# Expert up weights in two 4 MB transfers, and a reordered second-block projection

### What is the reference?

```python
def expert_block(args):                     # first block, for each expert e
    e, tok, g = args
    xb = hf[tok]
    gu = xb @ w1[e] + b1[e]
    gate = jnp.minimum(gu[:, :D_FF], SWIGLU_LIMIT)
    up = jnp.clip(gu[:, D_FF:], -SWIGLU_LIMIT, SWIGLU_LIMIT)
    act = (up + 1.0) * gate * jax.nn.sigmoid(SWIGLU_ALPHA * gate)
    return (act @ w2[e] + b2[e]) * g[:, None]
...
cols = u @ w_in[i]                          # second block
a_cols = cols[..., :A_COLS]                 # q, k, v, z of the attention branch
b_cols = cols[..., A_COLS:A_COLS + RW_COLS] # r, k, v, z and two low-rank inputs
...
cols = cols + (prev - cols) * mu            # in _rwkv7_time_mix, on b_cols
w_log = -jax.nn.softplus(-(w0 + jnp.tanh(wd) @ w_up)) - 0.5
decay = jnp.exp(-jnp.exp(w_log))
a = jax.nn.sigmoid(a0 + ad @ a_up)
kk = heads(k * k_k)
kk = kk / jnp.maximum(jnp.linalg.norm(kk, axis=-1, keepdims=True), 1e-12)
k = k * (1.0 + (a - 1.0) * k_a)
```

### Which lines change?

The up weights of an expert come in two transfers of 4 MB instead of four of 2 MB; a partition then receives four rows of w1 in a row (32 KB) instead of two (16 KB). A 4 MB transfer is issued when both pairs that it overwrites are free, and TensorE waits for it once for two of its four steps. The order of the first loads differs. The bias b1 lies on 64 partitions instead of 32, its second half on partitions 32 to 63, and the selector likewise. In the second block the r and k units come first, then v and z; the low-rank products stand between units of v and z, the q and k units of the attention branch follow, and the head sums stand in the stretch after that; element-wise work is spread between the weight splits, and some of it goes from GpSimd to VectorE. Filler products (stay_busy) are moved. The diff is cut to its core.

```diff
@@ the loads of the experts
-            def up_rows(e, j):
-                return w1[bass.ds(e, 1), 256 * j:256 * j + 256, :].rearrange("a (p i) n -> p (a i n)", i=2)
+            def up_rows(e, c):
+                return w1[bass.ds(e, 1), 512 * c:512 * c + 512, :].rearrange("a (p i) n -> p (a i n)", i=4)
...
-            sp.dma_start(b1_all, b1).then_inc(s_b1_loaded, 16)
-            sp.wait_ge(s_ring_used, C_OUT)
-            load_pair(0, 0, 2)
+            for b in range(2):
+                sp.dma_start(b1_all[N_EXP * b:N_EXP * b + N_EXP, :], b1[:, D * b:D * b + D]).then_inc(s_b1_loaded, 16)
             sp.wait_ge(s_o_done, 4)
-            for j in range(2):
-                load_pair(1, 1, j)
-            for j in range(2):
-                sp.wait_ge(s_w_rest, NPRE - PRE_SLOTS + 2 * j + 2)
-                load_pair(0, 0, j)
+            load_up(1, 1, 0)
+            sp.wait_ge(s_w_rest, NPRE)
+            load_up(0, 0, 0)
             sp.wait_ge(s_ring_used, NPRE)
-            for j in range(3, PER):
-                load_pair(0, 0, j)
+            load_up(0, 0, 1)
+            for j in range(4, PER):
+                load_down(0, 0, j)
...
-                for j in range(skip, PER):
+                for c in range(skip, 2):
+                    sp.wait_ge(s_ring_used, t * (PER * TURN) + (NPRE + PER * u + 2 * c + 1 - PAIRS + 1))
+                    load_up(e, u, c)
+                for j in range(4, PER):
                     sp.wait_ge(s_ring_used, t * (PER * TURN) + (NPRE + PER * u + j - PAIRS + 1))
-                    load_pair(e, u, j)
+                    load_down(e, u, j)
@@ the experts on TensorE
-                        mm(PS[CAP * c:CAP * c + CAP, 2 + b, :], e_sel[0:N_EXP, :],
-                           b1_all[:, D * b + 512 * c:D * b + 512 * c + 512], start=True, stop=False)
+                        es = slice(N_EXP * b, N_EXP * b + N_EXP)
+                        mm(PS[CAP * c:CAP * c + CAP, 2 + b, :], e_sel[es, :], b1_all[es, 512 * c:512 * c + 512],
+                           start=True, stop=False)
...
-                    p, n = pair_of_expert(u, j)
-                    pe.wait_ge(s_pair_loaded[p], pair_turn(t, p, n))
+                    if j % 2 == 0:
+                        p, n = pair_of_expert(u, j)
+                        pe.wait_ge(s_pair_loaded[p], pair_turn(t, p, n))
                     up(j, p).then_inc(s_ring_used, 1)
@@ the second block on TensorE
+            stay_busy(0, 8)
...
-            stay_busy(0, 18)
+            stay_busy(0, 17)
...
             for k in range(KT):
-                for half in range(2):
...
-                        unit_T(U_RW + 2 * k + half, k, 4 * half).then_inc(s_ring_used, 1)
-
-            pe.wait_ge(s_tanh_ready, 1)
-            pe.wait_ge(s_rw_mix, 1)
-            stay_busy(0, 4)
-            pe.wait_ge(s_rw_mix, 2)
...
-            pe.wait_ge(s_rw_mix, 8)
+                unit_T(U_RW + k, k, 0).then_inc(s_ring_used, 1)
+            pe.wait_ge(s_lora_evac, 1)
             for k in range(KT):
-                unit_T(U_QK + k, k, 4).then_inc(s_ring_used, 1)
+                unit_T(U_RW + 8 + k, k, 4).then_inc(s_ring_used, 1)
+                if k == 4:
+                    pe.wait_ge(s_tanh_ready, 1)
+                    pe.wait_ge(s_rw_mix, 4)
...
+                    t.then_inc(s_wl_done, 1)
             pe.wait_ge(s_wl_sig, 8)
...
+            for k in range(KT):
+                unit_T(U_QK + k, k, 0).then_inc(s_ring_used, 1)
...
+                if k == 1:
+                    head_sums()
@@ GpSimd (the same products are made on VectorE after the change)
-            pool.wait_ge(s_rw_mix, 4)
-            step(tt(tk(kk, S), tk(rw_k, S), Pn("k_k_2", 4, S), ALU.mult))
-            tt(kk_sq, kk, kk, ALU.mult).then_inc(s_kk_sq, 1)
...
-            gate_rest(U_GA, U_GB + 1)
+            pool.wait_ge(s_w_rest, NPRE + U_GA + 1)
+            gate_rest(U_GA + 1, U_GB + 1)
```

More of the change, by code:

```diff
@@ L202, in two_blocks @@
         b2_all, gT = buf(2, 0, 1024), buf(2, 1024, 1280)
-        b1_all = cst[0:N_EXP, C_AT["chunk_reset"][0]:C_AT["inv_count"][1]]
+        b1_all = C("inv_count")
         e_sel = buf(5, 896, 960)
@@ L425, in two_blocks @@
         POST = ([wi2[:, R0 + 2048:G0].rearrange("(a p) n -> p a n", p=128)]
-                + [rows_of(wi2[:, R0:R0 + 2048], k) for k in range(8)]
-                + [rows_of(wi2[:, c:c + 1024], k, 2) for c in (A0, A0 + 1024, G0, G0 + 1024) for k in (0, 2, 4, 6)]
+                + [rows_of(wi2[:, c:c + 1024], k, 2) for c in (R0, R0 + 1024, A0, A0 + 1024, G0, G0 + 1024)
+                   for k in (0, 2, 4, 6)]
                 + [rows_of(a["p_a_2"][0], k, 2) for k in (0, 2)] + [rows_of(a["w_ple_up_2"][0], 0, 2)]
@@ L449, in two_blocks, with up_slots, signals_a_turn @@
         s_pair_loaded = [s_slot_loaded[i] for i in (0, 2, 4, 6, 8, 10, 5)] + [s_pair7_loaded]
-        PAIR_LOADS = PER * N_EXP // PAIRS
         assert PER * TURN % PAIRS == 0 and N_EXP % TURN == 0
+        def up_slots(p):
+            if p >= PER:
+                return big[:, 2 * SLOT * (p - 3):2 * SLOT * (p - 1)]
+            return ring[:, 2 * SLOT * p:2 * SLOT * (p + 2)]
+        TURN_LOADS = [(u, j) for u in range(TURN) for j in (0, 2, 4, 5)]
         def pair_of_expert(u, j):
-            r = PER * u + j
-            return r % PAIRS, r // PAIRS
+            p = (PER * u + j) % PAIRS
+            return p, sum((PER * v + i) % PAIRS == p for v, i in TURN_LOADS[:TURN_LOADS.index((u, j))])
+        def signals_a_turn(p):
+            return sum((PER * v + i) % PAIRS == p for v, i in TURN_LOADS)
         def pre_loads(sl):
@@ L552, in _ @@
+            load_expert(0, 1, 1)
             for u in range(2, TURN):
@@ L564, in _ @@
                     sp.wait_ge(s_ov_sc, e * (N_BLK - 1) + 1)
-                    for j in range(PER):
-                        sp.dma_start(pair_slots(j), up_rows(e, j) if j < 4 else down_rows(e, j)).then_inc(s_ov_loaded, 16)
+                    for c in range(2):
+                        sp.dma_start(up_slots(2 * c), up_rows(e, c)).then_inc(s_ov_loaded, 16)
+                    for j in range(4, PER):
+                        sp.dma_start(pair_slots(j), down_rows(e, j)).then_inc(s_ov_loaded, 16)
                 sp.wait_ge(s_ov_sc, N_EXP * (N_BLK - 1) + 1)
@@ L897, in turn_x @@
             def turn_x():
-                for b in range(4):
-                    lo = 256 * (b // 2) + b % 2
-                    t = transpose(PS[:, 3, 128 * b:128 * b + 128], x_e[:, lo:lo + 255:2], ident)
+                for i in range(4):
+                    t = transpose(PS[:, 3, 128 * i:128 * i + 128], x_e[:, i:512:4], ident)
                 return t
@@ L907, in up_bias @@
                     for b in range(2):
-                        mm(PS[CAP * c:CAP * c + CAP, 2 + b, :], e_sel[0:N_EXP, :],
-                           b1_all[:, D * b + 512 * c:D * b + 512 * c + 512], start=True, stop=False)
+                        es = slice(N_EXP * b, N_EXP * b + N_EXP)
+                        mm(PS[CAP * c:CAP * c + CAP, 2 + b, :], e_sel[es, :], b1_all[es, 512 * c:512 * c + 512],
+                           start=True, stop=False)
             def up(j, p):
-                w = tk(pair_slots(p), 2 * D)
-                for i in range(2):
+                w = tk(up_slots(p), 2 * D)
+                for i in range(2 * (j % 2), 2 * (j % 2) + 2):
                     for b in range(2):
                         for c in range(2):
-                            t = mm(PS[CAP * c:CAP * c + CAP, 2 + b, :], xT_e[:, 2 * (j % 2) + i, j // 2, :],
-                                   w[:, i, D * b + 512 * c:D * b + 512 * c + 512], start=False, stop=j == 3 and i == 1)
+                            t = mm(PS[CAP * c:CAP * c + CAP, 2 + b, :], xT_e[:, i, j // 2, :],
+                                   w[:, i, D * b + 512 * c:D * b + 512 * c + 512], start=False, stop=j == 3 and i == 3)
                 return t
@@ L1000, in expert_products @@
                     down(n, p).then_inc(s_ring_used, 1)
-            pe.wait_ge(s_b1_loaded, 16)
+            pe.wait_ge(s_b1_loaded, 32)
             for u in range(TURN):
@@ L1027, in _ @@
                         for j in range(4):
-                            t = up(j, j)
+                            t = up(j, 2 * (j // 2))
                         t.then_inc(s_ov_up, 1)
@@ L1115, in _ @@
-            pe.wait_ge(s_rw_mix, 8)
-            for k in range(KT):
-                unit_T(U_QK + k, k, 4).then_inc(s_ring_used, 1)
-            pe.wait_ge(s_wl_sig, 8)
[L1120 to L1126, removed]
@@ L1127, in _ @@
-            t.then_inc(s_head_sums, 1)
+                unit_T(U_RW + k, k, 0).then_inc(s_ring_used, 1)
+            pe.wait_ge(s_lora_evac, 1)
+            for k in range(KT):
+                unit_T(U_RW + 8 + k, k, 4).then_inc(s_ring_used, 1)
+                if k == 4:
+                    pe.wait_ge(s_tanh_ready, 1)
+                    pe.wait_ge(s_rw_mix, 4)
+                    for j in range(4):
```

(167 more changed lines are left out.)

23 lines of the change are left out of this document (10 added, 13 removed).

### What did one profiled run look like?

How to read it: one execution, slowest core, us unless ns; L and a number is a source line. 1 busy time by engine, 2 the same in 40 slices (tenths; PEclk the granted TensorE clock), 3 DMA queues, 4 the chain that set the end, 5 groups by cost and what they waited for, 6 DMA issues and landing times.

```text
span 1541.3 us, 20937 instructions
## 1 busy us (share of the span) xinstructions
PE 1477.3 (96%) x8967; PEld 811.6 (53%) x8967; DVE 468.6 (30%) x696; ACT 385.1 (25%) x531; POOL 95.0 (6%) x78
## 2 busy tenths in 40 slices
PE   8999898999999999999999999999998989899997
PEld 8897774333333333333333333333325978888776
DVE  5474443111111112112112111112113466843365
ACT  5653532111111111111111111111104354411034
POOL 1310000000000000000000000000000031451000
PEclk9999999999999999999999999999998989999999
DMA  9546657999999999999999999999995534221332
GB/s 352 164 137 141 221 211 308 411 426 428 428 428 428 429 429 429 429 429 429 429 428 429 428 429 428 429 428 427 428 427 201 174 110 145 92 84 57 111 111 107
DMA packets 49200, 483.85 MB, mean 314 GB/s; under 512 B 5073, under 2 KB 6609, under 8 KB 23377
## 3 DMA queue, kind: packets, MB, share of 16 engines
q1 hardware_dynamic: 46256, 474.76, 75.3%
q0 software_dynamic: 1840, 6.05, 2.0%
q10 hardware_dynamic: 1040, 2.10, 0.4%
HBM read 479.74 MB, written 3.15 MB: 313 GB/s over the span
## 4 chain that ended last, share of the span: by engine, by line
PE 78%; DMA 13%; DVE 4%; ACT 3%; issue 1%; POOL 0%; SPq 0%; ACTq 0%; DVEq 0%; POOLq 0%
PE PS L917 23%; PE PS L936 12%; DMA ring<-in_w_expert_in_dram 11%; PE PS L649 4%; PE PS L650 4%; PE PS L651 4%; PE PS L908 3%; PE PS L893 3%; PE PS L943 3%; PE PS L1216 3%; PE PS L655 2%; DMA ring<-in_w_mem_q_dram 2%; PE PS L657 2%; PE PS L656 2%; PE PS L1175 2%; PE PS L901 1%
## 5 line engine op out<-in xcount | busy, mean ns | idle before, releaser
L917 PE MATMUL PS<-ring,big 128*64 128x512 f32 x1536 | 338.0, 594 | 5.8 <-DMA ring<-in_w_expert_in_dram 5.8
L2075 DVE TENSOR_SCALAR big<-PS 128x512 f32<-128x512 f32 x32 | 22.1, 692 | 701.9 <-PE PS L917 701.9
L917 PEld LDWEIGHTS PS<-ring,big 128*64 128x64 f32 x1536 | 107.5, 137 | 233.3 <-issue 218.8
L936 PE MATMUL PS<-ring,big 128*64 128x512 f32 x768 | 170.1, 595 | 0.0
L1575 ACT ACTIVATE big<-big 128x512 f32<-128x512 f32 x32 | 20.1, 630 | 480.1 <-DVE big L2075 480.1
L917 PE MATMUL PS<-big 128*64 128x512 f32 x512 | 113.5, 594 | 2.1 <-DMA big<-in_w_expert_in_dram 2.1
L649 PE MATMUL PS<-uT_high,w_high 128*128 128x256 f32 x352 | 105.7, 300 | 10.2 <-POOL w_rest L1803 5.4
L936 PEld LDWEIGHTS PS<-ring,big 128*64 128x64 f32 x768 | 53.9, 137 | 98.8 <-issue 97.3
L1424 ACT ACTIVATE w_high<-ring 128x1024 fp32r<-128x1024 f32 x65 | 68.6, 1058 | 137.6 <-PE PS L651 110.8
L650 PE MATMUL PS<-uT_rest,w_high 128*128 128x256 f32 x352 | 102.0, 290 | 0.0
L651 PE MATMUL PS<-uT_high,w_rest 128*128 128x256 f32 x352 | 101.2, 287 | 0.0
(11 more groups left out here) (420 smaller groups left out, 2031.4 us busy)
## 6 DMA issues: line engine op xcount, KB each, us to landing
ring<-in_w_expert_in_dram SPq DMA_DIRECT2D x96, 2048.0 KB, 23.8
ring<-in_w_expert_out_dram SPq DMA_DIRECT2D x48, 2048.0 KB, 26.8
big<-in_w_expert_in_dram SPq DMA_DIRECT2D x32, 2048.0 KB, 23.9
ring<-in_w_in_dram SPq DMA_DIRECT2D x32, 1024.0 KB, 5.0
big<-in_w_expert_out_dram SPq DMA_DIRECT2D x16, 2048.0 KB, 28.7
ring<-in_w_mem_kv_dram SPq DMA_DIRECT2D x8, 1024.0 KB, 5.3
ring<-in_w_out_dram SPq DMA_DIRECT2D x8, 1024.0 KB, 5.0
ring<-in_w_mem_q_dram SPq DMA_DIRECT2D x4, 1024.0 KB, 26.5
```

The source lines that it names most:

```text
L917: t = mm(PS[CAP * c:CAP * c + CAP, 2 + b, :], xT_e[:, 2 * (j % 2) + i, j // 2, :], w[:, i, D * b + 512 * c:D * b + 512 * c + 512], start=F ...
L936: t = mm(PS[CAP * c:CAP * c + CAP, 0, :], actT[:, i, n, :], w[:, i, 512 * c:512 * c + 512], start=n + i == 0, stop=n + i == 4)
```

### What were the times without the change?

| | |
|---|---|
| time, median of 3 runs | 1544.21 us (1543.01 to 1545.86) |
| the profiled execution's own time / its span | 1543.08 us / 1541.3 us |
| TensorE (PE) busy | 1477.3 us, 96% |
| VectorE (DVE), ScalarE (ACT), GpSimd (POOL) busy | 468.6, 385.1, 95.0 us |
| mean granted TensorE clock | 0.989 |
| main DMA queue | 46256 packets, 474.76 MB, 75.3% of 16 engines' span |
| chain that ended last | PE 78%, DMA 13%, DVE 4%, ACT 3% |

### What was expected?

The prediction took full DMA engines (428 GB/s) to bound the experts, and TensorE's idle time and lowered clock to be the loss in the second block. Sum: 1544 + 3 - 14 = 1533 us, range 1521 to 1543.

### Did it help?

Faster: a run takes 0.8% less time than it did.

The changed kernel takes 1532.32 us (median of 4 runs, 1529.92 to 1533.33), where the kernel before takes 1544.24: 0.992 of it, 95% interval 0.9903 to 0.9937, so 10 to 15 us less. The profiled execution spans 1531.4 us against 1541.3. First the page of the changed kernel: busy time by engine, the main DMA queue, and the chain that ended last.

A forecast was written before the change was run, and what follows sets the result against it.

The forecast's parts named there:

- 3 us lost in the experts: Experts: about 7 us lost to the 4 MB transfers, 4 us back from a better DMA rate, so 3 us slower.
- 14 us won in the second block: Second block: of 19.5 us idle or lost to the lowered clock, the new order returns 14 us.
- three stretches of 20 us: Second block: 18.80, 15.70 and 14.78 us of busy TensorE, 40.5 us at full clock, so 19.5 of 60 us lost.
- Most waits go: Second block: units between each product and what waits for it remove most TensorE waits, and with them the low clock.
- will hold up some splits: Second block: VectorE, 11.6 to 16.6 us busy of 20, takes over GpSimd's products and delays some splits.
- the DMA sets the end: Experts: DMA engines, full at 428 GB/s, set the pace; a faster TensorE only waits more for them.
- The guess of half a per cent for packets of 32 KB: Experts: packets of 32 KB raise the DMA rate half a per cent over some 900 us, 4 us back.
- two up steps to do instead of one: End of the experts: two up steps, not one, stand behind the last up transfer, 3.65 us more.
- the first reload inside the experts: Experts: the first 4 MB reload waits for two freed pairs instead of one, one up step (3.65 us) later.

### Why was the prediction right?

The prediction was 1533 us, from 3 us lost in the experts and 14 us won in the second block; 1532.32 us were measured. Both parts had the right sign, and both were somewhat too small, so that the sum came out.

**The main cause** is the new order in the second block. The prediction read three stretches of 20 us at the r, k, v, z projection, in which TensorE's work would have needed 40.5 us at full clock, and took 14 of the 19.5 us of idle time and lowered clock as gain. In the traces the stretch from TensorE's first products with the rest part of the second block's input to the pair products that wait for VectorE (1189 to 1342 us before, 1197 to 1332 after) is 17.5 us shorter: 6.8 us less idle time and 10.7 us less busy time, as the mean granted clock goes from 0.92 to 0.99. Much of what a wait costs here is thus not the wait, but the products behind it, which run on at half clock: the kernel before waits 1.9 us for the token shift and then works from 1245 to 1250 us at a granted clock of 0.50.

Which wait was worth how much can be estimated from the two traces: the idle time that went, and the busy time in windows of 5 us times the share of the clock that was missing there (before the change from 1240 to 1255 us, 1265 to 1275 and 1310 to 1325; the changed kernel runs at full clock from 1205 to 1332). The wait for the token shift comes to 1.9 + 4.7 us, the waits for VectorE's splits of the weights to 4.1 + 1.4, and those for splits that GpSimd makes to 0.9 + 2.7. That is 15.7 of the 17.5 us. "Most waits go", as the prediction had it, was about half right: 6.3 of 13.1 us of idle time are left, 3.7 of them for splits that GpSimd makes, but none of them is followed by a lowered clock.

The mechanism was tried on the changed kernel. With the low-rank products moved three units later, right ahead of the wait for their sigmoids, it took 1537.68 us, 5.4 more: one open wait of 4.1 us, and a lowered clock behind it. With the seven element-wise products that moved to VectorE back on GpSimd it took 1535.29 us, 3.0 more. By this the larger part, some 14 of the 17.5 us, goes with the order of the units and of the work between them; that order wasn't undone in a run, so this part is read from the traces and not shown by itself.

The 3 us have their mechanism in the kernel before, where VectorE's splits stand beside GpSimd's products. VectorE, then GpSimd:

```profile
1265.72 6.45 DVE L1905 TENSOR_TENSOR w_rest<-ring,w_high 128x1024 fp32r<-128x1024 f32 x2 [0.44 <-ACT w_high L1424]
1274.74 1.22 DVE L1905 TENSOR_TENSOR w_rest<-ring,w_high 128x1024 fp32r<-128x1024 f32 x1 [2.57 <-ACT w_high L1424]
```

```profile
1265.42 2.35 POOL L1811 TENSOR_TENSOR big<-big,ring 128x1024 f32<-128x1024 f32 x1 [15.31 <-DVE ring L2187]
1267.74 3.35 POOL L1813 TENSOR_TENSOR ring<-ring 128x1024 f32<-128x1024 f32 x1
1271.05 3.38 POOL L1814 TENSOR_TENSOR ring<-ring 128x1024 f32<-128x1024 f32 x1
```

Two splits take 6.45 us there, where one alone takes 1.23. The Trainium skill's page "SBUF — State Buffer" says, under "Who interferes with whom", that a VectorE instruction with two SBUF inputs and a GpSimd instruction that reads SBUF exclude each other, and the second waits until the first is done; the trace agrees: the two splits took 3.14 and 3.39 us, and each ended 1.1 us, nearly the time of a split alone, after the GpSimd product that it stood beside (1267.77 and 1271.09 us). The prediction had VectorE's greater load as a burden ("will hold up some splits"). It missed that GpSimd's products had held up VectorE more than they do on VectorE itself: the split line's mean falls from 1347 to 1224 ns.

**The experts, forecast 3 us slower, end 5.3 us later** in the profiled execution. That the DMA sets the end was right: the products of the bias, 27 us shorter in all, only turned into 25.9 us more of waiting. With the transfers of 2 MB back, the last scatter ended at 1173.96 us, as in the kernel before at 1173.82, and the kernel took 1528.03 us. The guess of half a per cent for packets of 32 KB was close: 428 became 431 GB/s, 0.7%, and in every kernel with the 4 MB transfers. At 900 us of full DMA that is 6 us, but the transfers lose more at both ends. At the start, the windows of the same 90 us (the last column is GB/s) of the kernel before

```profile
180.00:270.00 90.00, 81.40 (x437) 58.44 (x436) 33.07 (x58) 28.78 (x48) 0.00 (x0) 1.00 0.66 257
```

and of the changed one

```profile
180.00:270.00 90.00, 81.40 (x430) 57.44 (x428) 30.93 (x55) 28.02 (x47) 0.00 (x0) 0.94 0.56 225
```

hold 23.1 and 20.3 MB (257 and 225 GB/s times 90 us), and the 2.9 MB that are missing are 6.7 us at 431 GB/s. The better rate wins most of that back: the last up transfer is there at 1157.97 instead of 1156.11 us, 1.9 later. Behind it TensorE has two up steps to do instead of one, 7.1 instead of 3.7 us, and that is the other 3.4. The step that was too small is the late start: the forecast took one up step for it, 3.65 us, and looked for it at the first reload inside the experts. But 2.6 of the 2.9 MB are missing before the first expert begins: from 180 to 252 us the queue moved 255 GB/s before the change and 219 after (222 with the larger transfers alone). The kernel before issues pairs of the first expert at 178 us and from 210 us on; the changed one issues its first transfer for that expert at 224 us. The forecast put these first loads at nothing, though the diff shows them. Put into the kernel before with nothing else changed, the transfers cost 0.8 to 3.9 us by the runs.

The Trainium skill's page "DMA: Bandwidth & Descriptors" puts the limit of the SBUF side at 435 GB/s, under "Where 436 GB/s comes from"; a stretch of 300 us at 431 GB/s lies just below it. The same page of the Trainium skill says there that for transfers between HBM and SBUF the HBM side binds, at about 358 GB/s, which is its figure for a stack halved between two cores. That limit did not bind here: the one core that the kernel uses loaded 431 GB/s from HBM, and the measurement decides.

**A term was missing.** The prediction said nothing of the eight filler products ahead of the branch. They moved the transposes that open the second block from 7.7 to 12.7 us behind the experts' last products: without them the kernel took 1526.88 us, 5.4 us less. On the other side, VectorE now makes the rest part of the input ahead of a weight split, and by the two traces this brings the first rest products 2.7 us nearer to the transposes. What the forecast left out or had too small is +2.3 us in the experts, +5.0 and -2.7 us here, and -3.5 us in the second block; that these add up to only 1.1 us is luck, not reading.

### What carries over to other kernels?

Where TensorE waits between groups of products that don't depend on each other, put units of the one between product and wait of the other, and price such a wait with the half-clock work behind it: here 6.8 us less idle time brought 17.5 us. Where the DMA was full, a faster TensorE brought nothing, and the larger transfers had to earn back a later start and a coarser end before their better rate could count, which here they didn't. Look for the later start at the first loads, ahead of the loop, too. Filler belongs where the engine would be idle, and that has to be measured: here eight small products ahead of a branch cost 5 us.

### What did the runs show of the hardware?

- Four bias products of 32 rows (eight rows of the trace) on two groups of 32 rows took 1.09 us instead of 1.94 with all on the same rows.
- With the up weights in packets of 32 KB (transfers of 4 MB) the queue moved 431 GB/s over 300 us, in all five kernels that have them, and with packets of 16 KB (2 MB) 428, in both that have those. Whether the packet or the transfer does it, no run separates.
- Between the last product ahead of the branch and the first behind it TensorE issued nothing for 1.64 to 1.96 us where a scatter stood ahead, and for 4.69 to 4.82 us, in four kernels, where 16 short filler rows did. With the longer gap the 34 filler rows behind it took 5.69 to 6.13 us, against 4.06 without (at a granted clock of 1.00); the kernel before, with a gap of 1.94 us, took 5.91 us for 36 (at 0.70), so the short gap alone doesn't keep the clock up.
- A VectorE subtraction of 128x1024 from SBUF took 1.23 us alone, and 3.14 and 3.39 us beside GpSimd products that read SBUF.
